# Both projection jobs of a half unit ahead of its output products in a chunkwise recurrence

### What does this kernel compute?

```python
def step(S, inp):                       # one chunk
    qc, kc, vc, lc = inp
    b = jnp.cumsum(lc, axis=1)
    inter = jnp.einsum('bthd,bhde->bthe', qc * jnp.exp(b), S)
    diff = b[:, :, None] - b[:, None, :]
    decay = jnp.exp(jnp.where(tri[None, :, :, None, None], diff, -jnp.inf))
    scores = jnp.einsum('btshd,bshd->bhts', qc[:, :, None] * decay, kc)
    intra = jnp.einsum('bhts,bshe->bthe', scores, vc)
    bl = b[:, -1]
    S = jnp.exp(bl)[..., None] * S + jnp.einsum('bshd,bshe->bhde', kc * jnp.exp(bl[:, None] - b), vc)
    return S, inter + intra
```

### What was edited?

On TensorE groups 2k and 2k + 1 both stand before the output products of k, and nothing stands between those and the next scores. VectorE, which executes in the same order, takes both groups' work before `results(k)`. ScalarE's order and all data stay as they are.

```diff
@@ TensorE
                         tails(k + 1)
                         decays(k + 1)
-                    for j in PARTS[l]["at_step"][2 * k]:
-                        run_job(l, j)
+                    for at in (2 * k, 2 * k + 1):
+                        for j in PARTS[l]["at_step"][at]:
+                            run_job(l, j)
                     outputs(k)
-                    for j in PARTS[l]["at_step"][2 * k + 1]:
-                        run_job(l, j)
@@ VectorE
                     take_scores(k)
                     if k + 1 < NK:
                         queries(k + 1)
-                    if k >= 1:
-                        mixed(2 * k - 1)
+                    mixed(2 * k)
+                    mixed(2 * k + 1)
                     results(k)
-                    mixed(2 * k)
                     prepared(k)
-                mixed(2 * NK - 1)
```

### What does the profiler show before the change?

How to read it: one execution, slowest core, us unless ns; L and a number is a source line. 1 busy time by engine, 2 the same in 40 slices (tenths; PEclk the granted TensorE clock), 3 DMA queues, 4 the chain that set the end, 5 groups by cost and what they waited for, 6 DMA issues and landing times.

```text
span 2836.3 us, 31983 instructions
## 1 busy us (share of the span) xinstructions
PE 2557.8 (90%) x13412; PEld 1813.2 (64%) x13412; DVE 966.0 (34%) x2140; ACT 470.4 (17%) x819; POOL 256.8 (9%) x204
## 2 busy tenths in 40 slices
PE   7899988999999886999589989889999989599993
PEld 6676665655555465888477757656555555488882
DVE  0364334634444221111214643354444441211113
ACT  1221113410000031111022211143000000311112
POOL 0021112500000001000100111143000000100001
PEclk9899998999999977999769999999999999699997
DMA  6271000022322106999741000100233221289993
GB/s 246 87 217 44 30 30 23 1 89 89 119 110 84 74 30 256 366 365 369 275 158 45 31 31 30 41 13 31 75 119 119 92 102 48 90 310 367 363 356 135
DMA packets 88734, 386.95 MB, mean 136 GB/s; under 512 B 7184, under 2 KB 35216, under 8 KB 53392
## 3 DMA queue, kind: packets, MB, share of 16 engines
q1 hardware_dynamic: 64640, 298.86, 29.6%
q10 hardware_dynamic: 18192, 65.07, 5.7%
q0 software_dynamic: 5760, 20.97, 2.0%
HBM read 331.40 MB, written 53.48 MB: 136 GB/s over the span
## 4 chain that ended last, share of the span: by engine, by line
PE 86%; DVE 4%; POOL 3%; ACT 3%; DMA 2%; issue 1%; ACTq 0%; POOLq 0%; DVEq 0%
PE ps L603 31%; PE ps L709 13%; PE ps L636 7%; PE ps L649 6%; PE ps L717 6%; PE ps L630 3%; PE ps L771 2%; PE ps L743 2%; PE ps L856 2%; PE ps L595 2%; PE ps L701 2%; PE ps L840 2%; PE ps L829 2%; ACT h_sb L937 1%; POOL scr_sb L1607 1%
## 5 line engine op out<-in xcount | busy, mean ns | idle before, releaser
L603 PE MATMUL ps<-h_sb,ring_sb 128*128 128x128 f32 (+1 forms) x2176 | 599.4, 434 | 0.0
L603 PEld LDWEIGHTS ps<-h_sb,ring_sb 128*128 128x128 f32 x2176 | 333.8, 191 | 260.5 <-issue 260.4
L709 PEld LDWEIGHTS ps<-scr_sb,ring_sb 128*128 128x128 f32 x3200 | 373.9, 194 | 25.2 <-issue 25.2
L709 PE MATMUL ps<-scr_sb,ring_sb 128*128 128x128 f32 x3200 | 378.5, 277 | 2.4 <-ACT scr_sb L976 2.4
L649 PE MATMUL ps<-ring_sb,h_sb 128*128 128x256 f32 (+1 forms) x960 | 207.8, 376 | 34.8 <-ACT h_sb L937 20.2
L649 PEld LDWEIGHTS ps<-ring_sb,h_sb 128*128 128x128 f32 x960 | 176.4, 200 | 68.8 <-ACT h_sb L937 20.4
L636 PE MATMUL ps<-h_sb,ring_sb 128*128 128x320 f32 x704 | 203.1, 443 | 12.8 <-DVE fm_sb L1189 12.8
L636 PEld LDWEIGHTS ps<-h_sb,ring_sb 128*128 128x128 f32 x704 | 134.2, 193 | 77.0 <-DVE fm_sb L1189 14.5
L717 PE MATMUL ps<-ring_sb,scr_sb 128*128 128x512 f32 x400 | 179.6, 592 | 0.0
L1362 DVE COPY_PREDICATED scr_sb<-msk_sb,ps 128x128 f32<-128x128 uint8 x280 | 94.9, 339 | 187.1 <-PE ps L773 178.4
L969 ACT ACTIVATE scr_sb<-ps 128x640 f32<-128x640 f32 x64 | 45.0, 703 | 668.2 <-PE ps L603 668.2
(11 more groups left out here) (204 smaller groups left out, 2656.9 us busy)
## 6 DMA issues: line engine op xcount, KB each, us to landing
ring_sb<-ws SPq DMA_DIRECT2D x238, 1024.0 KB, 7.6
scr_sb<-sorted_rows ACTq DMA_DIRECT2D x50, 512.0 KB, 9.3
y_sorted<-fm_sb ACTq DMA_DIRECT2D x50, 512.0 KB, 9.4
mixb_sb<-ws SPq DMA_DIRECT2D x16, 1024.0 KB, 4.8
scr_sb<-ws SPq DMA_DIRECT2D x16, 1024.0 KB, 4.9
sorted_rows<-cst_sb SPq DMA_DIRECT2D x1, 12800.0 KB, 49.0
lpa_sb<-lpa ACTq DMA_DIRECT2D x2, 2562.0 KB, 9.8
x_sb<-xT ACTq DMA_DIRECT2D x1, 2560.0 KB, 19.5
```

What stands on the lines that cost most here:

```text
L603: mm = pe.matmul(dst[:, lo:hi_], w(k), src(k, lo, hi_), start=(k == 0), stop=(k == n_k - 1))
L709: mm = pe.matmul(dst[:, ft * P:(ft + 1) * P], w[:, k, :], hb[:, b % 2, k, :], start=(k == 0), stop=(k == KT - 1))
```

### How fast was the old version?

| what | value |
|---|---|
| median time, three runs | 2838.75 us (2838.72 to 2840.56) |
| profiled execution: its own time, its span | 2838.08 us, 2836.3 us |
| PE busy | 2557.8 us (90%) |
| DVE, ACT, POOL busy | 966.0, 470.4, 256.8 us |
| chain that ended last, by engine | PE 86%, DVE 4%, POOL 3%, ACT 3% |
| the two recurrences | about 147 to 434 us and 1540 to 1830 us |
| granted clock 281.0 to 302.2 us (first layer, k = 9 to 10) | 0.62 |
| granted clock 302.2 to 316.3 us | 1.00 |
| granted clock 404.4 to 421.4 us (k = 18) | 0.70 |
| PE waits in 1515 to 1815 us (second layer) | 7.3 us (L649 for DVE L1177), 6.4 us (L636 for DVE L1189), 4.6 us (L665 for DVE L1189), 3.7 us in two (L771 for DVE L1378) |

### What was predicted before the run?

The prediction took TensorE to bound the recurrence, everything else hiding behind its jobs. Its terms summed 22 + 19 + 6 + 4 - 36 = 15 us slower, so 2854 us, range 2842 to 2866 us.

### Faster or slower?

Run time went up by 0.74%.

| | before | changed |
|---|---|---|
| median time | 2839.65 us (2838.72 to 2840.80, 4 runs) | 2860.62 us (2857.80 to 2863.37, 4 runs) |
| profiled execution: its own time, its span | 2838.08 us, 2836.3 us | 2863.37 us, 2861.6 us |

The ratio is 1.0074, 95% interval 1.0056 to 1.0091: the change costs 21 us by the medians, and 25.3 us between the spans of the two profiled executions. The forecast was 2854 us in a range of 2842 to 2866 us. Lines of TensorE's part keep their numbers; in VectorE's part L1378 of before is now L1377, L1189 is L1188 and L1177 is L1176.

The account below looks back on a forecast made before the run.

Parts of the forecast that it names:

- second effect: Half units 0 to 2: results queue behind both gate tiles on VectorE; waits 25 us against 5.6 before, costing 19 us.
- The state update that nothing hides: Some 34 ordinary half units: next scores wait about 0.65 us for the state update, no job covering it; 22 us.
- What it gave for the clock: Long waits behind the gate work in half units 0 to 2 may lower TensorE's granted clock: 6 us.
- Given back: MLP and rotary products evicted before results: waits of 7.3 and 6.4 us go, with some slow clock; saves 36 us.
- The end of the recurrence: Rotary work before the last results, and first rotary product losing the outputs that covered its input's copy: 4 us.
- The other way that the prediction named: Gate work costs less beside slower TensorE, removed waits restore full clock, 50 us: about 2828 us; chance of faster 0.10.

### Why was the prediction right, and where its terms were off?

**Main cause.** The changed kernel is slower (2839.65 to 2860.62 us) mainly because VectorE now executes the backward gates' work of both job groups ahead of `results(k)` in half units 0, 1 and 2. The next scores wait for the state update in there: 4.2, 4.2 and 1.1 us in the first layer and 6.0, 6.0 and 2.1 us in the second, and TensorE's clock drops behind these waits. The new order in these three half units alone cost 29 us; the changed kernel with the results put ahead of the gate work there took 2828.2 us, 32 us less. Smaller waits in the other half units add to the loss, and a gain of some 32 us in half units 9 and 17 takes a large part back. The prediction had the gate work as its second effect, by the right mechanism, and 8 us too small (25 us forecast, 33.4 us in the traces), by the clock, as told below.

**The state update that nothing hides.** The prediction saw that the round from the last output product over VectorE's state update to the next scores is uncovered in each plain half unit, and put it at 0.65 us; the wait measured 0.67. But a plain half unit grew by 0.54 us only (14.05 to 14.60), so the 32 distances outside half units 0 to 2 and 19 cost 17.4 us, not 22. With the new order in 13 plain half units of each layer alone the kernel took 10 us more, where 26 times 0.54 is 14. This part belongs to TensorE's order: with that put back and VectorE's new order kept the kernel took 2845.8 us, and the plain half units were at 14.05 us again.

**The gate work: waits right, clock too small.** The prediction put the added waits at 19 us; the traces have 23.6 us after and 5.6 us before, 18.0 us more. What it gave for the clock, 6 us, is the mis-sized term: half units 0 to 4 grew by 34.5 us, of which 1.1 us are two plain ones and 18.0 us waits, so 15.4 us are left for TensorE running slower. TensorE's busy time says the same: the 325 matmul records of half units 0 to 3 took 49.5 us in each layer before, and 58.5 and 55.7 us after, 15.2 us more. Behind the first wait of 4.18 us the next scores' 28 matmuls of 64 columns took 3.25 us and not 1.78. Between 160 and 215 us the granted clock was 0.81 (a mixture of the 1.2 and 2.4 GHz levels), against 1.00 in the same half units with the results ahead of the gate work. The Trainium skill, in "TensorE: Matmul & The Clock Gate" (Part 1), says that the clock follows how busy TensorE has been just before. The trace agrees: 0.81 behind waits of 4.2 us, 1.00 without them. VectorE's queue is the other half of the mechanism: the results were ready to run at 158.3 us, when the outputs of half unit 0 ended, and began at 161.8 us behind the work of two gate tiles. "PSUM — Partial Sum Buffer" of the Trainium skill (Engine vs sequencer instructions) calls VectorE's queue strict first in, first out, and the trace agrees here too.

**Given back.** The prediction gave 36 us for the two waits of 7.3 and 6.4 us in each layer and the slow clock behind them. Half units 9 to 11 and 17 to 19 became shorter by 28.3 us in the two traces; with the 4.4 us that eight plain waits cost there and 1.7 us for the first rotary product, that is 34.4 us. With the new order in half units 9 and 17 alone the kernel took 2806.2 us, 32 us less. It is VectorE's order that does it: the MLP and rotary products leave PSUM ahead of the results and not behind the next queries. With TensorE's order put back these waits stayed away.

**The end of the recurrence.** The prediction gave 4 us for the rotary work ahead of the last results and for the first rotary product, which now waits 0.6 us for its input's copy. The traces have 6.5 us from the last scores to the attention, both layers together, and 1.7 us at the rotary product: 8.2 us. The new order in half units 18 and 19 alone cost 9 us. Of the 6.5 us, 3.8 are the later start of the normalisation's matmuls, which wait 4.2 us where they waited 2.1. The other 2.7 us lie between those matmuls and the attention: in the second layer they took 4.61 us in place of 2.40, at a granted clock of 0.50 in place of 1.00, and in the first 4.61 in place of 4.08, at 0.50 in place of 0.58. Whether the longer wait lowered the clock there, or the scatter between executions, stays open.

**The sum.** Forecast 22 + 25 + 4 - 36 = +15 us; read from the traces 17.4 + 33.4 + 8.2 - 34.4 = +25 us; the medians say +21. The mechanisms were right. Three terms favoured the change too much, by 8.4 us (gate work, for its clock), 4.2 us (the end) and 1.6 us (given back); the fourth, the state update, was 4.6 us too dear, and that it offset a third of the rest was luck. The other way that the prediction named, faster at about 2828 us, needed gate work that hides behind a slow TensorE. It did not: the wait behind half unit 1, whose scores ran at the low clock, was 4.17 us, as long as the one before it.

### What carries over to other kernels?

When one order is changed on two engines, follow both queues one step at a time: here TensorE's part cost 0.54 us a half unit, and VectorE's part made both a gain of 32 us in two half units and a loss of 29 us in three. In an in-order queue put what the next step of a recurrence waits for ahead of work that nobody waits for soon, and let evictions that free a slot not stand behind an unrelated wait; which of the state and such evictions should come first was not tested. A wait of some 4 us on TensorE has to be priced with the slow clock behind it, which here cost nearly as much again, while many waits of 0.67 us cost no more than themselves.

### What did the hardware show that was not expected?

How long the clock stays low behind a wait differs between executions of the same instructions. Half units 9 to 11 in the order of before hold the same two waits of 4.6 and 6.4 us each time, and took 40.43 and 36.26 us in the two layers of the kernel before, 36.33 and 37.77 us in the run with only half units 0 to 2 changed, and 40.71 and 36.66 us in the run with only the last two changed. That is over 4 us from one pair of waits. A shorter wait can do it too. In half unit 2 of the second layer, in the order of before both times, first in the kernel before and then in the run with only the last two half units changed:
```profile
1573.64 1.78 PE L771 MATMUL ps<-scr_sb 64*128 64x64 f32 x28 [1.84 <-DVE st_sb L1378]
...
1571.69 2.75 PE L772 MATMUL ps<-scr_sb 64*128 64x64 f32 x28 [1.84 <-DVE st_sb L1382]
```
The granted clock over this half unit was 1.00 in the first and 0.81 in the second, which cost 3.3 us. The times of one kernel scatter too, 2829.2 to 2848.2 us over 19 runs of the kernel before on one chip; that this comes from such stretches was not shown.

Also unexpected: a wait seen by TensorE is not all added. In the plain half units 0.67 us of idle time made a half unit 0.54 us longer. Ahead of the scores the row of the weight loads shows 0.44 us of idle time in the old order and 0.89 us in the new, so part of the pause was there before and the matmuls' row did not show it; this was not isolated.
